# Slot table built from one-hot products, and a finer hand-over from the shared expert to the expert loop

**Profile.** The page is one execution under the profiler, slowest core; times in us unless marked ns, Lnnn a source line. Parts: engine busy times, 40 slices in busy tenths (PEclk is TensorE's granted clock), DMA queues, the critical chain, the costliest instruction groups (busy, mean ns, idle before and its releaser), DMA issues.

```text
span 2460.0 us, 34908 instructions
## 1 busy us (share of the span) xinstructions
PE 2268.0 (92%) x10428; PEld 1733.6 (70%) x10428; DVE 1764.7 (72%) x1956; ACT 1339.8 (54%) x1718; POOL 994.4 (40%) x614
## 2 busy tenths in 40 slices
PE   2899999788899998999499999999999999999997
PEld 2687777544466665774278788888888888888886
DVE  7314666688532334474589999999999999999997
ACT  4213534588510112220167777777777777787875
POOL 1000000277410000115646655665666655555554
PEclk9899999899999999989799999999999999999999
DMA  7021011000223334122367777798887544543343
GB/s 276 18 69 35 26 44 52 14 1 1 93 79 106 103 94 159 52 95 104 116 253 230 245 219 218 237 319 299 268 250 237 177 124 131 190 123 89 97 148 111
DMA packets 138797, 338.18 MB, mean 137 GB/s; under 512 B 30257, under 2 KB 77361, under 8 KB 115953
## 3 DMA queue, kind: packets, MB, share of 16 engines
q1 hardware_dynamic: 99872, 269.82, 30.6%
q0 software_dynamic: 38864, 67.55, 12.4%
HBM read 542.04 MB, written 77.79 MB: 252 GB/s over the span
## 4 chain that ended last, share of the span: by engine, by line
PE 72%; DVE 8%; issue 6%; ACT 6%; POOL 4%; DMA 4%; SPq 0%; DVEq 0%; POOLq 0%; ACTq 0%
PE ps L645 67%; PE ps L856 4%; ACT tmp L931 3%; POOL slot_table L1883 3%; DMA gate_up<-in_w_e_up 2%; DMA region<-in_w_ada 1%; ACT region L931 1%; PE ps L874 1%; DVE tmp L1282 1%; DVE gate_up_parts L1744 1%; DVE rows_low L1738 1%; DVE gate_parts L1532 1%; DMA region<-in_w_out 0%; DVE down_low L1725 0%; POOL keep_low L1843 0%
## 5 line engine op out<-in xcount | busy, mean ns | idle before, releaser
L645 PE MATMUL ps<-gate_up_parts,rows_high 128*128 128x512 f32 x2032 | 643.6, 398 | 15.0 <-DVE rows_low L1738 15.0
L1744 DVE TENSOR_TENSOR gate_up_parts<-gate_up,gate_up_parts 128x2048 fp32r<-128x2048 f32 x256 | 576.9, 2294 | 3.8 <-ACT gate_up_parts L1158 3.8
L1158 ACT CAST gate_up_parts<-gate_up 128x2048 fp32r<-128x2048 f32 x256 | 476.2, 1911 | 47.2 <-DMA out_rows<-region 39.0
L645 PEld LDWEIGHTS ps<-gate_up_parts,rows_high 128*128 128x128 f32 x2032 | 375.7, 190 | 91.3 <-issue 13.7
L645 PE MATMUL ps<-gate_up_parts,rows_low 128*128 128x512 f32 x1016 | 400.5, 394 | 0.0
L645 PE MATMUL ps<-region 128*128 128x512 f32 (+10 forms) x1392 | 354.6, 467 | 33.0 <-ACT region L931 14.6
L1907 POOL DMA_INDIRECT out_rows<-region,tmp x127 | 277.6, 2185 | 201.2 <-issue 84.5
L1918 POOL TENSOR_TENSOR down_low<-region,down_high 128x1024 fp32r<-128x1024 f32 x127 | 308.2, 2427 | 7.1 <-issue 3.1
L645 PEld LDWEIGHTS ps<-region 128*128 128x128 f32 (+3 forms) x1392 | 149.2, 169 | 206.1 <-issue 153.6
L1896 POOL DMA_INDIRECT region<-h_rows,tmp x128 | 137.3, 1072 | 304.9 <-PE ps L856 258.0
L1173 ACT CAST down_high<-region 128x1024 fp32r<-128x1024 f32 x254 | 253.3, 1047 | 1.0 <-DMA region<-in_w_e_down 1.0
(11 more groups left out here) (279 smaller groups left out, 3874.7 us busy)
## 6 DMA issues: line engine op xcount, KB each, us to landing
gate_up<-in_w_e_gate SPq DMA_DIRECT2D x128, 1024.0 KB
gate_up<-in_w_e_up SPq DMA_DIRECT2D x128, 1024.0 KB
region<-in_w_e_down SPq DMA_DIRECT2D x127, 1024.0 KB
region<-in_w_in SPq DMA_DIRECT2D x36, 512.0 KB, 4.2
region<-in_w_ada SPq DMA_DIRECT2D x64, 256.0 KB, 2.7
region<-in_w_ada SPq DMA_DIRECT2D x4, 2048.0 KB, 16.1
region<-in_x SPq DMA_DIRECT2D x16, 512.0 KB, 13.6
out_rows<-region SPq DMA_DIRECT2D x9, 512.0 KB, 2.6
```

What stands on the lines that cost most here:

```text
L645: return pe.matmul(o, l, r, start=start, stop=stop, skip_group_check=skip)
L1158: act.copy(gu_hi[b][:, :, ks, :], e_gu[b][:, :, ks, :]).then_inc(w_hi, 1)
L1744: dve.tensor_tensor(gu_lo[b][:, :, ks, :], e_gu[b][:, :, ks, :], gu_hi[b][:, :, ks, :].bitcast(F32), ALU.subtract).then_inc(w_lo, 1)
```

**Old kernel.**

- median of 3 runs: 2465.03 us (2460.69 to 2472.77)
- profiled execution: 2461.97 us, span 2460.0 us
- TensorE busy: 2268.0 us (92% of the span)
- VectorE busy: 1764.7 us (72%)
- ScalarE busy: 1339.8 us (54%)
- GpSimd busy: 994.4 us (40%)
- chain that ended last: TensorE 72%, VectorE 8%, GpSimd 4% (the table's scatters 3%)

**Computes.**

```python
def routed_experts(h, w_router, router_bias, w_gate, w_up, w_down):
    scores = jax.nn.sigmoid(h @ w_router)
    choice = scores + router_bias
    ...                                  # the best 4 of 8 groups
    _, idx = lax.top_k(jnp.where(expert_mask, choice, -jnp.inf), TOP_K)
    sel = jnp.take_along_axis(scores, idx, axis=1)
    gates = sel / jnp.sum(sel, axis=1, keepdims=True) * ROUTED_SCALE
    ...
    slot_tok = jnp.full((n_slots,), T, jnp.int32).at[dest].set(flat_tok[order])
    slot_w = jnp.zeros((n_slots,), jnp.float32).at[dest].set(flat_w[order])
    ...
    def expert_block(acc, inp):
        tok, w, e = inp
        rows = h_pad[tok]
        y = swiglu(rows, w_gate[e], w_up[e], w_down[e])
        return acc.at[tok].add((y * w[:, None]).astype(acc.dtype)), None

h2 = (rms_norm(x, norm2_g) * (1 + scale2) + shift2).reshape(B * S, D)
ffn = swiglu(h2, w_s_gate, w_s_up, w_s_down) + routed_experts(h2, ...)
x = x + gate2 * ffn.reshape(B, S, D)
```

**Patch.** The table in HBM, its 64 scatters and its filling with padding at the start are gone. For every unit of four choices of a token tile (16 units, "tb"), VectorE makes two one-hot matrices, of the slot's row (slot modulo 128) and of its expert tile; GpSimd and ScalarE multiply the second by the token number, by the high part of the gate and by its low part; and TensorE adds up the products of the two in one PSUM bank, out of which VectorE copies the table. The units stand between the shared expert's products, two after one of them, three after each of the next four, and two after the first down tile; three sets of buffers turn. The first "sg" and the first "su" product move forward between the last transposes and router products. Each shared weight has its own semaphore. ScalarE issues the stores of the output tiles, each with a semaphore of its own, so that the loop's first steps wait for single stores; the first tile's weight split is done among the down products. The loads of the second tile's weights wait for the last "tb" product. The two buffers of the split gate and up weights change places.

```diff
...
-        for t in range(TT + 3):
+        shared = [(kind, f, half) for f in range(2) for half in range(2) for kind in ("sg", "su")]
+        for t in range(TT + 1):
             if t < TT:
                 for half in range(2):
                     job("out", t, half)
             if t >= 3:
                 job("rt", t - 3)
-            if 2 <= t < TT + 2:
+            if t >= 2:
                 for kh in range(2):
                     job("tr2", t - 2, kh)
-        shared = [(kind, f, half) for f in range(2) for half in range(2) for kind in ("sg", "su")]
+        job(*shared.pop(0))
+        for kh in range(2):
+            job("tr2", TT - 1, kh)
+        job("rt", TT - 2)
+        job(*shared.pop(0))
+        job("rt", TT - 1)
+        units = iter(range(2 * TT))
         for n, j in enumerate(shared):
             job(*j)
             if n == 0:
                 job("pos")
                 job("cnt")
                 job("eid")
+            else:
+                for _ in range(2 if n == 1 else 3):
+                    job("tb", next(units))
         for t in range(TT):
             for half in range(2):
                 job("sd", t, half)
+            if t == 0:
+                for u in units:
+                    job("tb", u)
...
             for b in range(2):
+                if b:
+                    wait_filled(sp, "tb", 2 * TT - 1)
                 load_gate_up(b, b)
                 load_down(b, b)
-            for t in range(TT):
-                sp.wait_ge(acc_half, 2 * t + 2)
-                sp.dma_start(out[P * t:P * t + P, :], x2[:, t, :]).then_inc(acc_out, 16)
...
+                elif kind == "tb":
+                    u = j[1]
+                    pe.wait_ge(hot_ready, u + 1)
+                    pe.wait_ge(hot_gate, u + 1)
+                    pe.wait_ge(hot_pool, u + 1)
+                    for q in range(4):
+                        last = mm(ps[7][:, 0:3 * P], hot_row[u % 3][:, q, :],
+                                  hot_val[u % 3][:, q, :, :].rearrange("p v i -> p (v i)"),
+                                  u == 0 and q == 0, u == 2 * TT - 1 and q == 3, True)
...
+                elif kind == "tb":
+                    u = j[1]
+                    act.wait_ge(hot_ready, u + 1)
+                    act.wait_ge(gates_ready, 2 * (u // 2) + 2)
+                    for q in range(4):
+                        s = 4 * u + q
+                        ins = A(hot_val[u % 3][:, q, 1, :], hot_tile[u % 3][:, q, :], ACT.Identity,
+                                scale=gate_hi[:, s:s + 1].bitcast(F32))
+                    ins.then_inc(hot_gate, 1)
+                elif kind == "sd" and j[2]:
+                    t = j[1]
+                    act.wait_ge(acc_half, 2 * t + 2)
+                    act.dma_start(out[P * t:P * t + P, :], x2[:, t, :]).then_inc(acc_out[t], 16)
+                    if t == 2:
+                        wait_filled(act, "su", 1, 1)
+                        weights_hi(0, 0, False)
+                    if t == 4:
+                        act.wait_ge(tab_ready, 3)
+                        for b in range(2):
+                            gather_index(b, b, False)
...
-            act.wait_ge(acc_out, 16 * (TT + 1))
-            weights_hi(0, 0, False)
+            act.wait_ge(acc_out[2], 16)
+            move_xT(0, 0)
...
+            def gates_of_slots(t):
 
                 wide = [P, TOPK, NE]
...
+                at = slice(TOPK * t, TOPK * t + TOPK)
+                step(V(eqb[:, 0], bc(r_sl[:, t:t + 1, :], wide), bc(s8[:, at].unsqueeze(2), wide), ALU.is_equal))
+                step(V(eqb[:, 0], eqb[:, 0], bc(r_gate[:, t:t + 1, :], wide), ALU.mult))
+                step(dve.tensor_reduce(gate8[:, at], eqb[:, 0], AX, ALU.add))
+                dve.tensor_copy(gate_hi[:, at], gate8[:, at]).then_inc(gates_ready, 1)
+                dve.wait_ge(gates_ready, 2 * t + 1)
+                V(gate_lo[:, at], gate8[:, at], gate_hi[:, at].bitcast(F32), ALU.subtract).then_inc(gates_ready, 1)
+
+            def one_hots(u):
+
+                wide = [P, 4, P]
+                at = slice(4 * u, 4 * u + 4)
+                if u == 0:
+                    dve.wait_ge(iota_ready, 1)
+                if u >= 3:
+                    wait_filled(dve, "tb", u - 3)
+                iota = bc(iota_f.unsqueeze(1), wide)
+                V(hot_row[u % 3], iota, bc(row_f[:, at].unsqueeze(2), wide), ALU.is_equal)
+                V(hot_tile[u % 3], iota, bc(tile_f[:, at].unsqueeze(2), wide), ALU.is_equal).then_inc(hot_ready, 1)
+
+            def slot_table():
+
+                wait_filled(dve, "tb", 2 * TT - 1)
+                dve.tensor_scalar(tab[:, :, 0], ps[7][:, 0:P], float(T), None, ALU.add).then_inc(tab_ready, 1)
+                dve.tensor_copy(tab[:, :, 1], ps[7][:, P:2 * P]).then_inc(tab_ready, 1)
+                dve.wait_ge(tab_ready, 2)
+                V(tab[:, :, 1], tab[:, :, 1], ps[7][:, 2 * P:3 * P], ALU.add).then_inc(tab_ready, 1)
...
+                    if half and t in (3, 4):
+                        dve.wait_ge(acc_out[t - 3], 16)
+                        dve.memset(xg[t - 3], 0.0).then_inc(xg_zero, 1)
+                    if half and t in (5, 6):
+                        weights_lo_half(0, 0, t - 5)
...
-            dve.wait_ge(acc_out, 16 * (TT + 1))
-            for b in range(2):
-                dve.memset(xg[b], 0.0).then_inc(xg_zero, 1)
-            weights_lo(0, 0)
+            rows_lo(0, 0)
             weights_lo(1, 1)
-            dve.wait_ge(tab_in, 16)
-            rows_lo(0, 0)
+            dve.wait_ge(acc_out[4], 16)
             product(0, 0, False)
             rows_lo(1, 1)
+            for t in (5, 6, 7):
+                dve.wait_ge(acc_out[t], 16)
...
-            pool.wait_ge(pad_out, 16)
-            for s in range(TT * TOPK):
-                if s % TOPK == 0:
-                    pool.wait_ge(pay_ready, s // TOPK + 1)
-                pool.indirect_dma_start(out=tab_d, out_offset=bass.IndirectOffsetOnAxis(ap=rowi[:, s:s + 1], axis=0),
-                                        in_=pay[:, s, :], in_offset=None).then_inc(scat_out, 16)
-            pool.wait_ge(scat_out, 16 * TT * TOPK)
-            pool.dma_start(tab, tab_d.rearrange("(p i) c -> p i c", p=P)).then_inc(tab_in, 16)
-            pool.wait_ge(acc_out, 16 * (TT + 1))
-            pool.wait_ge(xg_zero, 2)
+            pool.iota(iota_f, pattern=[[1, P]], base=0, channel_multiplier=0,
+                      allow_small_or_imprecise_dtypes=True).then_inc(iota_ready, 1)
+            for u in range(2 * TT):
+                pool.wait_ge(hot_ready, u + 1)
+                pool.tensor_scalar(hot_val[u % 3][:, :, 0, :], hot_tile[u % 3], tokid[:, u // 2:u // 2 + 1], None,
+                                   ALU.mult)
+                pool.wait_ge(gates_ready, 2 * (u // 2) + 2)
+                for q in range(4):
+                    s = 4 * u + q
+                    ins = pool.tensor_scalar(hot_val[u % 3][:, q, 2, :], hot_tile[u % 3][:, q, :],
+                                             gate_lo[:, s:s + 1], None, ALU.mult)
+                ins.then_inc(hot_pool, 1)
...
```

More of the change, by code:

```diff
@@ L86, in build_program @@
         A_HT, A_O, A_QK, A_VI, A_HG, A_W = 0, 8192, 16384, 24576, 32768, 45056
-        gu_parts = [over(f"gate_up_parts{b}", A, 8192) for b, A in enumerate((A_HG, A_O))]
+        gu_parts = [over(f"gate_up_parts{b}", A, 8192) for b, A in enumerate((A_O, A_HG))]
         xg_hi_mem, xg_lo_mem = over("rows_high", A_HT + 2048, 2048), over("rows_low", A_W, 2048)
@@ L100, in build_program @@
         triangles = over("triangles", A_W + 2048, 2 * P)
+        gate_high = over("gate_high", A_HG + 9216 + 3 * NE, NE)
+        row_one_hot = [over(f"row_one_hot{r}", A_QK + 6144 + 512 * r, 512) for r in range(3)]
+        one_hot_values = [over(f"one_hot_values{r}", A, 1536) for r, A in enumerate((A_VI, A_VI + 1536, A_W + 1536))]
         tokw_high = {"i": over("tok_w_high_i", A_HG, 4096), "v": over("tok_w_high_v", A_HG + 8192, 4096)}
@@ L206, in build_program @@
         r_gate = sqx[:, :].rearrange("p (t e) -> p t e", e=NE)
-        padtab = sqx[:, 0:2 * P].rearrange("p (i c) -> p i c", c=2)
         c_col, sc_col, g1_col = (sb(n, [P, KD]) for n in ("c_col", "sc_col", "g1_col"))
@@ L229, in build_program @@
         rsm = part(A_HG + 9216, 16, NE)
-        pay, rowi = part(A_HG + 9216 + 12 * NE, NE, 2), rsm[:, 14, :].bitcast(U32)
-        s8 = rsm[:, 11, :]
+        s8, row_f, tile_f, gate8, gate_lo = (rsm[:, i, :] for i in (11, 0, 1, 2, 4))
+        gate_hi = part(0, NE, of=gate_high)
+        iota_f = part(A_W + 3584, P)
+        hot_row = [part(0, 4, P, of=m) for m in row_one_hot]
+        hot_tile = [part(A, 4, P) for A in (A_QK + 7680, A_VI + 3072, A_VI + 3584)]
+        hot_val = [part(0, 4, 3, P, of=m) for m in one_hot_values]
         zrow = part(A_HG + 10240, D)
@@ L242, in build_program @@
         v_d = nc.dram_tensor("values", (T, SBW), F32, kind="Internal").ap()
```

(104 more changed lines are left out.)

**Effect.** Change in run time: +2.3%.

The changed kernel takes 2520.63 us (median of 4 runs, 2517.24 to 2527.96) against 2464.82 us (4 runs), a ratio of 1.0226 with a 95% interval of 1.0192 to 1.0261. The change made the kernel 2.3% slower, where 20 us less were forecast.

What follows compares the result with a forecast made beforehand. The prediction took TensorE to set the expert loop's time, with the gain in the hand-over before it: 31 + 3 + 4 - 14 - 5 = 19 us gained, about 2446 us, rounded to 2445 us, range 2432 to 2457 us.

Steps and rivals of the forecast that it cites:

- TensorE's wait of 31.8 us for the gathered rows goes away: Hand-over before the expert loop: removing the 64 GpSimd scatters should remove nearly all of TensorE's 31.8 us stop; 31 us counted.
- The new work fits beside six shared products, with 3 us of stalls: Shared expert's products: VectorE's 39 us and GpSimd's 43 us of table work fit beside six, but barely; 3 us of stalls allowed.
- GpSimd needs 43 us for 16 units, 1.27 us and four times 0.35 us each: Table units on GpSimd: an estimated 1.27 us plus four small operations of 0.35 us per unit, 43 us in all.
- The prediction's own way to lose: GpSimd's small operations cost about 1 us each: unit 5.3 us, table about 40 us later, down products queue, time near 2480 us.
- The moved products fill the 4.2 us in which TensorE waited for the router's transposed rows: Router stage: two moved shared products fill most of TensorE's 4.2 us wait, 3 us counted; routing comes some 7 us later.
- The 64 one-hot products cost TensorE about 14 us: New table work on TensorE: 64 products at most 0.23 us each, about 14 us against the gain.
- 4 us come back in the first tile: Expert loop's start: first tile's 24 products took 7.78 us against 5.50 us two tiles on; with other small losses, about 4 us return.

**Why the prediction was wrong.**

The prediction said 2445 us (2432 to 2457) with the chance of a slower kernel at 0.06; measured were 2520.63 us against 2464.82. Its steps:

- **TensorE's wait of 31.8 us for the gathered rows goes away.** It did: 4.1 us are left in front of the loop. The table on the chip and the single store semaphores together took it away; no run took the two apart.
- **The new work fits beside six shared products, with 3 us of stalls.** This step failed, and it is the main cause of the slower kernel. Each engine works through one job list in order. VectorE made the one-hots of the next table units only behind the evacuation of a product, GpSimd waited for the one-hots, TensorE waited for GpSimd before it began the next product, and VectorE waited for that product. So GpSimd's 73.8 us and TensorE's products largely added up: TensorE stood 53.2 us for the units, and GpSimd 35.9 us between them. With VectorE's one-hots made ahead of the evacuation the kernel took 2495.7 us, with GpSimd's four small operations per unit made one it took 2504.4 us, and with both 2474.6 us, against 2520.6 us for the change. Together they give back 46 of the 56 us.
- **GpSimd needs 43 us for 16 units, 1.27 us and four times 0.35 us each.** It needed 73.8 us: 1.73 us for the token numbers and 4 x 0.734 us for the low gate values. Undisturbed by VectorE the four took 4 x 0.59 us; the 0.35 us was an estimate for which no row showed an operation of that size. The prediction's own way to lose was priced from a unit of 5.3 us at 2480 us; 4.6 us were enough for 2520.6, since it still counted on GpSimd working on end from the routing on.
- **The moved products fill the 4.2 us in which TensorE waited for the router's transposed rows.** They gained nothing net: 2.7 us of that wait stayed, 3.0 us came for the shared gate weight, which had not landed, and the positions came 11.3 us later, where some 7 us were forecast. In the kernel before, with nothing else changed but a semaphore for each shared weight, moving them cost 0.3% (2474.4 against 2466.7 us, interval of the ratio 1.0008 to 1.0054), as the routing led to the scatters and these to the loop. In the changed kernel, putting them back gained nothing (2528.7 us), since there the units hung on the products and not on the end of the routing.
- **The 64 one-hot products cost TensorE about 14 us.** They cost 21.8 us. The forecast holds for the full clock, at which four of them took 0.94 us, 15 us in all, but ten of the sixteen units came behind a wait for GpSimd and took 1.62 us. The shared products paid as well: the granted clock of the stretch was 0.76 instead of 0.86, and the three of them behind a stop took 8.3 to 9.8 us against 7.0 us behind work. In the 11 us from 1140 us on, in which TensorE did only one unit's four products and was busy for 1.6 us, 0.50 was granted, the lower level of 1.2 GHz. The Trainium skill (TensorE: Matmul & The Clock Gate, What's actually happening) gives an idle or cold array that level; the trace agrees.
- **4 us come back in the first tile.** They did not. The first tile's 24 products still took 7.35 us, and the second tile's began 20.7 us behind the first's against 11.0 before, as VectorE had the splits of the first two tiles' weights still to do when the loop began. From the first transposes to the end it was 1237.4 us, before 1235.1.

In sum, the spans differ by 58.5 us: 11.3 us up to the positions, 29.4 us more idle and 15.5 us more busy time of TensorE from there to the loop, and 2.3 us in the loop. The 29.4 us are the 53.2 us of new waits less the 27.7 us that went, and small ones. Even with VectorE's one-hots made early and GpSimd's four operations made one, 2474.6 us, the kernel was no faster than the one before (ratio 1.0021, 1.0000 to 1.0042): from the positions to the loop it took 113.0 us, and the kernel before, with its 64 scatters, 112.9 us. TensorE still waited 17.7 us for units there and was busy 85.2 us instead of 78.1, though two shared products had moved out of the stretch. With these two put back as well (2474.9 us; the profiled execution was its fastest, 2464.6 us) the stretch took 116.7 us, with 14.0 us less idle and 17.8 us more busy time than in the kernel before. So the gain that was forecast was not there even with most of the series taken out: the one-hot products and the waits that were left cost as much as the wait for the gathered rows. Which of the waits could still be taken out stays open.

**What to carry to other kernels.**

Where several engines walk one job list, work that is "put beside" a product runs beside it only if no engine in the loop has to pass that product first; follow one unit through every engine's order before its times are taken as hidden. Here that order turned 74 us of GpSimd work into 53 us of waits on TensorE. A ring of few buffers can tie the engines together in the same way: with the order mended, VectorE waited 25.4 us for TensorE to give back one of three; no run changed their number. And before an early start is given to work that "fills a gap", look at what the delayed step leads to: the routing fed the longest chain of the stage, and with the products moved in the kernel before it ended 10.4 us later and the kernel took 7.8 us more, for a gap of 4.2 us.

**What the runs showed of the hardware.**

- On GpSimd the operation with one tensor input and a scalar per partition was the slower one: tensor_scalar of 128x512 took 1557 ns at least, tensor_tensor of the same shape 1033 ns. The 128x128 form took 592 ns, so, worked out from the two sizes, about 2.5 ns per column and 270 ns for each instruction. By the Trainium skill (GPSIMD Engine Reference, elementwise cycle accounting) a two-input operation runs at about 2.6 cycles per element at 1.2 GHz, which for 512 columns is an estimate of 1.1 us; the runs agree. The same page (engine selection) calls one-input operations roughly line-rate, which at one column per cycle of 1.2 GHz is an estimate of 0.83 ns per column; for this form the measurement decides, and its 2.5 ns are three times that.
- GpSimd and VectorE slow each other. The operation of 1557 ns took up to 2467 ns, the one of 592 ns up to 1392 ns, when VectorE made one-hots or gate sums at the same time, and VectorE's product for the gate sums took 1.06 us beside GpSimd against 0.69 us. The Trainium skill (SBUF — State Buffer, SBUF: two separate sides) tells of a port pair that the two share as an exclusive lock held for the whole instruction, for VectorE operations with two SBUF inputs among others. The rows agree that the two hold each other up, but, as the profile places them, not that one stands until the other ends: VectorE's product of 1.06 us at 1175.76 us began 0.54 us behind the start of a GpSimd operation of 1.94 us and ended 0.34 us ahead of its end. A unit took 4.6 us in the mean and 1.56 + 4 x 0.59 = 3.9 us undisturbed, which makes 11 us over the 16 units.

```profile
1175.22 1.94 POOL L1961 TENSOR_SCALAR one_hot_values<-region,tokid 128x512 fp32r<-128x512 f32 x1 [11.58 <-DVE region L1520]
1175.76 1.06 DVE L1504 TENSOR_TENSOR region<-region,sqx 128x512 f32<-128x512 f32 x1
```

- Issuing 64 indirect DMAs one by one had looked like the expensive way: 74.1 us of GpSimd and 19.2 us between them. Yet they ran beside TensorE's products without stopping them. The last one began at 1214.5 us, so only about 22 of the 31.8 us in which TensorE stood were scatters; the table's way back and the first gather took the rest.

```profile
L1883 POOL DMA_INDIRECT slot_table<-region x64: 965/970/2946, 1122.2 to 1214.5; - x64
```
